# Slots of the expert loop let in by tables at every wait, instead of at fixed fractions of each stage

## The chip, the core and the metric

The kernel runs on one core of a Trainium2 chip. The metric is the device time of one execution in microseconds (us).

## What is computed

The input x has 512 tokens of 1024 values. Two transformer blocks follow each other. The first mixes an S5 state-space branch and a sliding-window attention branch, the second a sparse attention and a short convolution. Each ends in a PEER layer: for every token 128 of 16384 experts are chosen, and each expert is one row of a table u and one row of a table v.

```python
x = first_block(x, ...)     # norm, w_in, S5 + attention, w_out, then peer_mixer
return second_block(x, ...) # norm, w_in, nsa + conv, w_out, then peer_ffn, last norm
# peer, for each block of 128 tokens, e runs over 8 heads x 16 chosen experts:
a = einsum('cd,ced->ce', xb, u_tab[eb])
w = gb * gelu(a)
out = einsum('ce,ced->cd', w, v_tab[eb])
```

All data are float32.

## The kernel before

**Slots.** The tokens go in tiles of 128 rows, four for the first block (n = 0 to 3) and four for the second (n = 4 to 7). For a tile the PEER layer needs 128 (token, expert) gathers for each of its 128 columns k, so there are 8 x 128 = 1024 slots. Slot s does four things on four engines: GpSimd gathers a row of u and a row of v for each of the 128 tokens (one indirect DMA, L2402); VectorE multiplies and sums the u row with the token (`dot`, L415), ScalarE takes gelu and makes a diagonal of the weight (`weigh`), and TensorE multiplies the v row by that diagonal and adds it up in PSUM (`vmm`, L1724). The ring holds NU = 5 rows of u and NV = 10 of v: the gather of slot s waits for the dot of slot s - 5 and for the vmm of slot s - 10. Its indices come from `top_part` on VectorE, so tile n must have gone through its stages before its slots.

**Stages.** Everything else is a stage of a tile (first block) or of a pair of tiles (second block, a = 4 and a = 6): norm, win (the input projection), qk, mid (attention and S5), branch, route, top; for a pair norm, win, conv, cmp, att, wout, route. Projections read their weights in units of 512 KB, which the queue of SyncE loads into seven slots of `wsl`, in the order of their use; unit k + 7 is loaded when unit k has been used. A unit of the first block is two matmuls of 128x512 (L1804), one of a pair eight matmuls of 128x256 (L2098) or four of 128x280.

**The order of the work.** Each engine runs one program in order: pieces of stages, and between them slots. `slots(x)` issues all slots below x on that engine. Before, `pace(n, part, f)` calls `slots(place(n, part, f))`, where `place` reads a hand-made scale (`L1_PARTS`, `FIRST_PARTS`, `L2_PARTS`): in a stage the slots lie evenly, the same scale for VectorE, ScalarE and TensorE. From the second block on, the heads of `top_part` are attached to slots of VectorE (`tops`), as are the ends of tiles (`turn_at`, `last_at`). In mid VectorE also paces between the instructions of the scan (the inner `step` of `mid1`). Two places bind stages to slots: the transposes of stage qk of tile n wait in `banks_back` for `fin` of tile n - 2, which follows that tile's last slot, and `att2` waits for `fin` of tile 2.

```python
def place(n, part, f=0.0):
...
def pace(n, part, f=0.0):
    slots(place(n, part, f))
```

## Time and profile before

| What | us |
|---|---|
| Median of 3 runs | 3268.03 |
| Lowest and highest run | 3267.31, 3278.98 |
| Span of the profiled execution | 3270.5 |
| TensorE busy in it | 2451.9 |
| VectorE busy in it | 2294.5 |
| ScalarE busy in it | 1330.3 |

The span runs from the first to the last instruction of the profiled execution. No other time is given for that execution, so its span stands for it; it is 2.5 us above the median of the runs. Rows of the view by windows give, for a stretch, the busy time of each engine with its number of instructions, then the granted TensorE clock as a share of full speed, the mean busy share of the 16 DMA engines and what they moved in GB/s. An instruction of TensorE in the profile is half a float32 matmul, so a slot is 8 of them there, and 4 in the listings of the order below.

### The profile page before, as it was taken

The numbers are of one execution on the slowest core, as the hardware profiler recorded it, in microseconds if no ns is written. First come the engines' busy times: TensorE is split into PE (matmuls) and PEld (weight loads), VectorE is DVE, ScalarE is ACT, GpSimd is POOL, SyncE is SP. The second block draws the span as 40 slices with busy tenths as digits, with TensorE's granted clock in tenths as the row PEclk, the third lists the DMA queues.
The fourth block names the chain that finished last, engine by engine and source line by source line (L and its number), as shares of the span: only waits on it lengthen the run. The fifth ranks groups of instructions, "written<-read, shape, count | busy, mean of one in ns | idle before, by whom it ended". The sixth has DMA issues, their size and how long they took to land.

```text
span 3270.5 us, 40585 instructions
## 1 busy us (share of the span) xinstructions
PE 2451.9 (75%) x14052; PEld 1038.4 (32%) x14052; DVE 2294.5 (70%) x5529; ACT 1330.3 (41%) x3602; POOL 1134.4 (35%) x1038
## 2 busy tenths in 40 slices
PE   8969779786797777968787859868988655555555
PEld 3433333223332233335442426423434211111111
DVE  8439793878839787385875595887866777777644
ACT  2114432444414444243483343468834433333222
POOL 0012342324414243242343343344433444443432
PEclk9979879887798987989888979888888777777777
DMA  8899999999999999999999999999999999999997
GB/s 255 310 361 415 417 400 386 404 405 416 413 380 415 414 410 414 377 391 389 379 389 392 392 407 397 401 420 419 401 418 405 404 420 419 417 414 415 418 419 322
DMA packets 214057, 1295.01 MB, mean 396 GB/s; under 512 B 26934, under 2 KB 30294, under 8 KB 82776
## 3 DMA queue, kind: packets, MB, share of 16 engines
q0 software_dynamic: 148320, 1076.50, 81.1%
q1 hardware_dynamic: 64860, 213.81, 17.1%
q8 instruction: 110, 1.80, 0.2%
q10 hardware_dynamic: 672, 2.12, 0.2%
q14 instruction: 95, 0.78, 0.1%
HBM read 1289.62 MB, written 2.71 MB: 395 GB/s over the span
## 4 chain that ended last, share of the span: by engine, by line
PE 37%; DMA 23%; DVE 20%; issue 10%; POOL 4%; ACT 4%; POOLq 0%; ACTq 0%; DVEq 0%
PE ps L1724 11%; PE ps L1804 10%; DMA ring<-in_k_uv,idx 9%; DMA ring<-in_k_vu,idx 9%; DVE ring L415 8%; PE ps L2098 6%; POOL ring L2402 4%; DMA wsl<-in_k_wu 4%; PE ps L2108 2%; DVE big L470 2%; ACT L1251 1%; PE ps L1979 1%; PE ps L1781 1%; ACT diag L1251 1%; PE ps L1935 1%
## 5 line engine op out<-in xcount | busy, mean ns | idle before, releaser
L1724 PE MATMUL ps<-ring,diag 64*64 64x512 f32 x8192 | 1253.5, 737 | 486.1 <-ACT diag L1251 453.3
L415 DVE CUSTOM_DVE_ANT_0 ring<-ring,xn 128x1024 f32<-128x1024 f32 x1024 | 1239.9, 1221 | 458.4 <-DMA ring<-in_k_vu,idx 238.4
L2402 POOL DMA_INDIRECT ring<-in_k_vu,idx x514 | 563.7, 1097 | 1127.2 <-DVE aw L415 651.4
L2402 POOL DMA_INDIRECT ring<-in_k_uv,idx x510 | 564.6, 1107 | 934.3 <-DVE aw L415 621.8
L1724 PEld LDWEIGHTS ps<-ring,diag 64*64 64x64 f32 x8192 | 308.4, 157 | 1241.3 <-ACT diag L1251 715.1
L1251 ACT ACTIVATE aw<-aw 128x2 f32<-128x2 f32 x512 | 103.6, 202 | 1005.8 <-DVE aw L415 1004.4
L1251 ACT ACTIVATE diag<-gid,aw 128x64 f32<-128x64 f32 x1024 | 311.9, 342 | 334.8 <-PE ps L1724 318.8
L1251 ACT ACT_TABLE_LOAD x339 | 434.9, 1283 | 22.4 <-issue 10.4
L1804 PE MATMUL ps<-wsl,xT 128*128 128x512 f32 x896 | 425.3, 622 | 19.0 <-DMA wsl<-in_k_wu 14.7
L1251 ACT ACTIVATE gid<-ident,gate 128x64 f32<-128x64 f32 x1024 | 292.4, 332 | 0.0
L1804 PEld LDWEIGHTS ps<-wsl,xT 128*128 128x128 f32 x896 | 168.0, 196 | 275.7 <-issue 239.4
L2098 PE MATMUL ps<-pers,wsl 128*128 128x256 f32 x896 | 211.8, 390 | 4.7 <-DVE pers L1202 3.7
L2098 PEld LDWEIGHTS ps<-pers,wsl 128*128 128x128 f32 x896 | 168.1, 193 | 72.8 <-issue 51.6
L1979 PE MATMUL ps<-pers,rowB 128*128 128x64 f32 x192 | 43.5, 421 | 68.9 <-DVE rowB L758 48.4
L415 DVE DVE_READ_ACCUMULATOR2_ANT aw<- 128x1 f32 x1024 | 84.6, 83 | 0.0
L1251 ACT ACTIVATE big<-ps 128x512 f32<-128x512 f32 (+4 forms) x58 | 30.4, 541 | 122.6 <-PE ps L1804 89.6
L1979 PEld LDWEIGHTS ps<-pers,rowB 128*128 128x128 f32 x192 | 41.6, 328 | 79.1 <-issue 79.1
L2108 PE MATMUL ps<-wsl,pers 128*128 128x512 f32 (+1 forms) x128 | 52.9, 562 | 11.4 <-DMA wsl<-in_k_wu 9.9
L1804 PE MATMUL ps<-wsl,fin 128*128 128x512 f32 x128 | 60.9, 622 | 0.1
L470 DVE TENSOR_TENSOR big<-big 128x512 f32<-128x512 f32 x68 | 47.0, 692 | 19.3 <-ACT big L1251 17.1
L2258 PE MATMUL ps<-pers 128*128 128x64 f32 x320 | 49.1, 304 | 15.0 <-DVE pers L1123 15.0
L1781 PE MATMUL ps<-ident,xr 128*128 128x128 f32 x144 | 26.2, 334 | 41.8 <-DVE xr L474 29.8
(266 smaller groups left out, 2118.6 us busy)
## 6 DMA issues: line engine op xcount, KB each, us to landing
wsl<-in_k_wu SPq DMA_DIRECT2D x342, 512.0 KB
wsl<-in_k_wmod SPq DMA_DIRECT2D x40, 512.0 KB
ring<-in_k_vu,idx POOLq DMA_INDIRECT x514
ring<-in_k_uv,idx POOLq DMA_INDIRECT x510
ring<-in_k_wmod SPq DMA_DIRECT2D x8, 512.0 KB, 10.1
wsl<-in_k_wu SPq DMA_DIRECT2D x8, 280.0 KB
hres<-in_x SPq DMA_DIRECT2D x4, 512.0 KB, 4.8
pers<-L1d POOLq DMA_DIRECT2D x8, 256.0 KB, 13.2
```

The source lines that it names most:

```text
L415: V(v.tensor_tensor_reduce(u_row(s), u_row(s), xn[:, n % 3, :], 1.0, 0.0, ALU.mult, ALU.add, aw[:, b, k:k + 1]), ("dot", s))
L470: return v.tensor_tensor(out, a_, b_, op)
L1251: return a.activation(out, in_, f, **kw)
L1724: r = t.matmul(PA[half][64 * q:64 * q + 64, :], diag[64 * half:64 * half + 64, s % (2 * PAIR), :], v_row(s)[64 * half:64 * half + 64, 512 ...
L1781: r = t.transpose(PS[bank][:, at + j * 128:at + (j + 1) * 128], s_, ident[:, :])
L1804: r = t.matmul(PS[bank][:, 0:nn], lhsT(kk_), wsl[:, at % NWS, j, 0:nn], start=(kk_ == 0 and not offset), stop=(kk_ == nk - 1))
L1935: x = t.matmul(PS[2 + b][:, 256 * h + 128 * z:256 * h + 128 * z + 128], BT[32 * j:32 * j + 32, 4 * z + c, :], uT[32 * j:32 * j + 32, c, :] ...
L1979: x = t.matmul(PS[4 + h // 8][:, 64 * (h % 8):64 * (h % 8) + 64], PT1[:, r, 128 * k:128 * k + 128], v1[:, (n + 1 + k) % 2, 64 * g:64 * g + ...
L2098: r = t.matmul(PS[banks[c // 2]][:, 256 * (c % 2):256 * (c % 2) + 256], wsl[:, at % NWS, i, 128 * c:128 * c + 128], XT[:, kk_, :], start=( ...
L2108: r = t.matmul(PS[banks[j]][:, 0:nn], left(kk_)[:, 128 * j:128 * j + 128], wsl[:, at % NWS, i, 0:nn], start=(kk_ == 0), stop=(kk_ == nk - 1))
L2258: r = t.matmul(PS[4 + br][:, 64 * h:64 * h + 64], PT2[:, k % 2, at:at + 128], vsn[:, m, 128 * br + 64 * g:128 * br + 64 * g + 64], start=( ...
L2402: Q(p.indirect_dma_start(out=both_rows(s), out_offset=None, in_=tab, in_offset=bass.IndirectOffsetOnAxis(ap=idx[:, n % 2, k:k + 1], axis=0 ...
```

## The change

`place`, `pace` and the scales are gone. Each of the three engines has a table, and a count of the places it has passed. `step()` stands where `pace` stood; `hold(mark)` is `step()` and then the wait, and it takes the place of nearly every wait of the stages. At pass p the engine issues all slots whose entry in the running sum of its table is at most p. New are also a wait of ScalarE ahead of its squares in qk, `hold("perm", n - 2)`, and lower bounds on VectorE's slot ahead of two stage pieces. The tables hold 1034 numbers each; one line of one is shown.

```diff
+V_STEPS = (
+    71, 3, 0, 13, 0, 0, 1, 1, 3, 2, 2, 2, 3, 2, 1, 3, 2, 5, 0, 3, 1, 5, 1, 4, 0, 4, 1, 1, 3, 2, 1, 1, 4, 1, 2, 4, 1,
...
+TOPS_4 = 566
...
+def bisect(order, passed):
+
+    return sum(at <= passed for at in order)
...
-            def pace(n, part, f=0.0):
-                slots(place(n, part, f))
+            def step():
+
+                V.passed += 1
+                slots(bisect(order, V.passed))
+
+            def hold(*mark):
+                step()
+                V.wait_ge(*mark)
...
             def win1(n):
                 for b in range(8):
-                    pace(n, "win", b / 8)
+                    step()
                     if b < 6:
-                        top(n - 1, b + 2, lambda f: place(n, "win", (2 * b + 1.8 * f) / 16))
-                    pace(n, "win", (2 * b + 1.5) / 16)
+                        top(n - 1, b + 2)
+                    step()
                 gates(n - 1, 7)
...
             def mid1(n):
                 for g in range(4):
-                    at = [13 * g]
-
-                    def step():
-                        at[0] += 1
-                        here = V.here
-                        pace(n, "mid", at[0] / 54)
-                        V.stage(here)
-                    pace(n, "mid", at[0] / 54)
+                    step()
                     att_scores(n, g, step)
...
-                V.wait_ge("lnr_p", n)
+                hold("lnr_p", n)
+                slots(128 * (n - 2) if n > 1 else 4 * n)
...
+                if later:
+                    slots(TOPS_4)
...
             def qk_squares(n):
                 S.stage("qk")
-                S.wait_ge("we", n, 3)
+                if n >= 2:
+                    hold("perm", n - 2)
+                hold("we", n, 3)
...
             def win2(a):
                 for k, at, b, u, nk, nn in of_pair(a, "win"):
-                    pace(a, "win", k / 24)
+                    step()
                     T.stage("win")
-                    T.wait_ge("unit", at)
+                    hold("unit", at)
```

No matmul, transfer or vector instruction is added or taken away; the order of the stage pieces among themselves, and of the slots among themselves, stays on each engine. What moves is how they are interleaved. In the listings `ps<-ring,diag 64x512` (L1724, after the change L1815) is the vmm, four to a slot.

**TensorE, projection win of the pair of tiles 4 and 5.** Before, from the transposes ahead of it (`x8` of 128x256 is one unit, `x4` of 128x280 as well):

```order
L1781 MATMUL ps<-ident,big 128x128 x8
L1724 MATMUL ps<-ring,diag 64x512 x8
L2098 MATMUL ps<-pers,wsl 128x256 x8
L1724 MATMUL ps<-ring,diag 64x512 x8
L2098 MATMUL ps<-pers,wsl 128x256 x8
L1724 MATMUL ps<-ring,diag 64x512 x4
L2098 MATMUL ps<-pers,wsl 128x256 x8
```

And now the whole projection, up to the matmul of the convolution's norm:

```order
L1878 MATMUL ps<-ident,big 128x128 x8
L1815 MATMUL ps<-ring,diag 64x512 x8
L2195 MATMUL ps<-pers,wsl 128x256 x64
L2205 MATMUL ps<-wsl,pers 128x280 x16
L2195 MATMUL ps<-pers,wsl 128x256 x96
L1815 MATMUL ps<-ring,diag 64x512 x12
L2235 MATMUL ps<-big,ones 128x256 x4
```

Before, one or two slots stood behind each unit; now the 24 units stand in one piece, with no slot between them. It is the same for the pair of tiles 6 and 7.

**VectorE, stage mid of tile 2, from the copy of the turned scores to the start of the next group.** `ISA ring,aw` with `ISA aw` is one dot. Before:

```order
L758 COPY rowB<-ps 128x512
L415 ISA ring,aw<-ring,xn 128x1024
L415 ISA aw 128x1
L470 TENSOR_TENSOR big<-big,pers 128x512
L470 TENSOR_TENSOR big<-fin,pers 128x512
L415 ISA ring,aw<-ring,xn 128x1024
L415 ISA aw 128x1
L470 TENSOR_TENSOR big<-big 128x512
L470 TENSOR_TENSOR big<-big,pers 128x512
L415 ISA ring,aw<-ring,xn 128x1024
L415 ISA aw 128x1
L470 TENSOR_TENSOR big<-fin,pers 128x512
```

And now:

```order
L840 COPY rowB<-ps 128x512
L495 ISA ring,aw<-ring,xn 128x1024
L495 ISA aw 128x1
L556 TENSOR_TENSOR big<-big,pers 128x512
L556 TENSOR_TENSOR big<-fin,pers 128x512
L495 ISA ring,aw<-ring,xn 128x1024
L495 ISA aw 128x1
L556 TENSOR_TENSOR big<-big 128x512
L556 TENSOR_TENSOR big<-big,pers 128x512
L556 TENSOR_TENSOR big<-fin,pers 128x512
L556 TENSOR_TENSOR big<-big 128x512
L495 ISA ring,aw<-ring,xn 128x1024
```

There are fewer dots among the same stage pieces. Counted from `uT` to `av` (the whole of qk and mid), VectorE did 58, 60 and 60 slots beside tiles 1, 2 and 3; now it does 45, 48 and 47.

**TensorE, end of the projection win of tile 2 and start of qk.** Before:

```order
L1801 MATMUL ps<-big,ones 128x512
L1804 MATMUL ps<-wsl,xT 128x512 x4
L1724 MATMUL ps<-ring,diag 64x512 x8
L1804 MATMUL ps<-wsl,xT 128x512 x4
L1724 MATMUL ps<-ring,diag 64x512 x4
L1781 MATMUL ps<-ident,xr 128x128 x4
```

Now:

```order
L1898 MATMUL ps<-big,ones 128x512
L1901 MATMUL ps<-wsl,xT 128x512 x8
L1815 MATMUL ps<-ring,diag 64x512 x72
L1848 MATMUL ps<-big,ident 64x512 x4
L1815 MATMUL ps<-ring,diag 64x512 x12
L1878 MATMUL ps<-ident,xr 128x128 x4
```

The slots that no longer lie inside the stages stand in one row ahead of qk, 18 and 3 of them around the turning of tile 0's result (`ps<-big,ident 64x512`), for which qk's transposes wait.

Slots of VectorE that lie beside the other stretches, counted in the same way, before and now:

| Stretch (VectorE) | before | now |
|---|---|---|
| branch and route, `av` to `QT`, tiles 1, 2, 3 | 15, 15, 15 | 18, 18, 18 |
| win of pair 4, `xT` to `cm` | 33 | 9 |
| win of pair 6, `xT` to `cm` | 32 | 6 |
| att of pair 4, `a_nm` to `o1` | 33 | 29 |
| att of pair 6, `c_end` to `o1` | 86 | 69 |
| wout of pairs 4 and 6, `onT` to `h` | 11, 18 | 8, 8 |
| route of pairs 4 and 6, `h` to `q_e` | 14, 24 | 14, 16 |

## Rows read from the trace of the kernel before

**Rows 1.** Page, busy tenths in 40 slices of the span; GB/s moved.

```profile
DVE  8439793878839787385875595887866777777644
PEclk9979879887798987989888979888888777777777
DMA  8899999999999999999999999999999999999997
GB/s 255 310 361 415 417 400 386 404 405 416 413 380 415 414 410 414 377 391 389 379 389 392 392 407 397 401 420 419 401 418 405 404 420 419 417 414 415 418 419 322
```

**Rows 2.** Page, DMA: the gathers' queue, and the units' issues.

```profile
q0 software_dynamic: 148320, 1076.50, 81.1%
...
wsl<-in_k_wu SPq DMA_DIRECT2D x342, 512.0 KB
```

**Rows 3.** Windows from 2568.6, slots 752 to 1008: all engines; then L415 alone.

```profile
2568.60:3216.10 647.50, 362.77 (x2068) 86.62 (x2072) 449.24 (x1063) 216.22 (x717) 273.33 (x258) 0.76 1.01 418
...
2568.60:3216.10 647.50, 314.06 (x512) 0.76 1.01 418
```

**Rows 4.** Windows: all between the first and the last slot.

```profile
226.40:3242.00 3015.60, 2252.71 (x12722) 937.11 (x12722) 2157.98 (x5200) 1277.24 (x3489) 1122.56 (x1018) 0.84 1.00 406
```

**Rows 5.** Windows: win of pairs 4 and 6; then L1724 alone.

```profile
1439.10:1569.30 130.20, 120.08 (x656) 75.02 (x648) 73.43 (x192) 40.42 (x116) 37.36 (x34) 0.96 1.01 381
1953.40:2066.70 113.30, 113.06 (x616) 72.73 (x620) 74.87 (x201) 41.08 (x113) 36.36 (x33) 1.00 1.00 398
...
1439.10:1569.30 130.20, 37.53 (x296) 8.74 (x288) 0.96 1.01 381
1953.40:2066.70 113.30, 33.34 (x264) 7.83 (x268) 1.00 1.00 398
```

**Rows 6.** Chain that ended last, in order of time, in win of pair 4.

```profile
1440.07 3.65 PE ps L2098 x16
...
1459.43 30.48 DMA wsl<-in_k_wu
```

**Rows 7.** Timeline of GpSimd's queue there, with idle time before the instruction.

```profile
1496.01 0.93 POOL L2402 DMA_INDIRECT ring<-in_k_vu,idx  x1 [14.27 <-PE ps L1724]
```

**Rows 8.** Windows: qk and mid of tiles 1, 2, 3; then L415 alone, tile 2.

```profile
339.80:492.90 153.10, 107.12 (x714) 51.08 (x714) 134.03 (x247) 65.83 (x198) 63.99 (x58) 0.79 1.00 407
736.70:892.60 155.90, 109.66 (x774) 53.72 (x766) 137.58 (x252) 67.56 (x203) 67.75 (x60) 0.79 1.01 415
1139.70:1291.90 152.20, 108.98 (x742) 51.86 (x734) 136.85 (x252) 67.57 (x203) 66.96 (x60) 0.80 1.00 412
...
736.70:892.60 155.90, 73.28 (x120) 0.79 1.01 415
```

**Rows 9.** Windows: branch and route of tiles 1, 2, 3; then L1724 alone, tile 2.

```profile
492.90:581.30 88.40, 83.41 (x288) 32.69 (x288) 28.98 (x50) 20.86 (x55) 17.10 (x15) 0.94 0.99 388
892.60:981.10 88.50, 82.97 (x288) 32.68 (x288) 28.94 (x50) 19.49 (x50) 16.80 (x15) 0.94 0.97 381
1291.90:1380.50 88.60, 82.98 (x288) 32.67 (x288) 28.99 (x50) 19.52 (x50) 17.23 (x16) 0.94 0.96 382
...
892.60:981.10 88.50, 18.20 (x120) 3.70 (x120) 0.94 0.97 381
```

**Rows 10.** Windows: att, wout, route of pair 4; att, wout, route of pair 6.

```profile
1643.90:1734.70 90.80, 70.04 (x468) 37.33 (x464) 58.35 (x149) 68.96 (x178) 38.22 (x33) 0.84 0.98 392
1748.90:1792.40 43.50, 43.29 (x152) 15.64 (x156) 18.98 (x31) 7.33 (x28) 11.39 (x10) 0.94 0.98 383
1792.40:1847.80 55.40, 50.26 (x268) 30.78 (x260) 26.05 (x45) 19.62 (x52) 19.63 (x16) 0.94 0.97 384
2165.80:2389.50 223.70, 187.70 (x1088) 83.68 (x1092) 164.04 (x414) 173.09 (x371) 91.91 (x86) 0.82 1.00 412
2411.80:2470.40 58.60, 51.58 (x228) 18.18 (x228) 32.64 (x64) 15.24 (x50) 20.78 (x19) 0.94 1.01 417
2470.40:2539.20 68.80, 59.43 (x316) 34.15 (x320) 47.82 (x104) 30.98 (x82) 24.83 (x23) 0.88 0.99 394
```

More of the change, by code:

```diff
@@ L778, in mid1 @@
                     s5_out(n, g, step)
-                pace(n, "mid", 53 / 54)
+                step()
                 s5_y(n, 3)
@@ L975, in win2 @@
             def win2(a):
-                pace(a, "win", 0.0)
+                step()
                 V.stage("win")
@@ L1137, in att2 @@
                 for k in range(count):
-                    pace(a, "att", k / (count + 3))
+                    step()
                     bias_max(k)
@@ L1143, in att2 @@
                         ends(k - 4)
-                pace(a, "att", (count + 2) / (count + 3))
+                step()
                 turned(count - 2)
@@ L1617, in att2 @@
                 for k in range(count + 2):
-                    pace(a, "att", k / (count + 3))
+                    step()
                     S.stage("att")
@@ L1773, in slots, with step, hold @@
                 T.stage(back)
-            def pace(n, part, f=0.0):
-                slots(place(n, part, f))
+            def step():
+                T.passed += 1
+                slots(bisect(order, T.passed))
+            def hold(*mark):
+                step()
+                T.wait_ge(*mark)
             def turn(srcs, bank, *marks, at=0):
@@ L1982, in mid1 @@
                     T(x, ("a_pv", n, g))
-                pace(n, "mid", 52 / 54)
+                step()
                 s5y(n, 3)
@@ L2261, in att2 @@
                 for k in range(count + 3):
-                    pace(a, "att", k / (count + 3))
+                    step()
                     if k < count:
```

716 lines of the change are left out of this document (354 added, 362 removed), and 84 rows, old and new, of tables (A_STEPS, T_STEPS, V_STEPS).

## Prediction

> **What bounds the kernel now.** I read the page first, for which engine is full at which time; then windows over the stages, then the chain and the waits. On the page the DMA share is full in nearly every slice from the fourth to the last, while no computing engine is, and the rate varies between 377 and 420 GB/s [rows 1]. Where only slots run, the rate is 418 GB/s and a slot takes 647.5 / 256 = 2.53 us, with VectorE busy 69% and TensorE 56% [rows 3]. A slot moves 1076.5 MB / 1024 = 1.051 MB, a unit of weights 0.524 MB [rows 2], so at 418 GB/s they cost 2.515 and 1.254 us. From the first slot to the last, 3015.6 us at 406 GB/s [rows 4] are 2929 us of transfers at 418 and 87 us in which the transfers were **starved**. The change moves no byte, so the time changes only by starved time. That is the quantity I follow: in a stretch, its time less slots x 2.515 less units x 1.254; for the kernel before, time x (1 - rate / 418).
>
> The first 226 us, in which tile 0 is made ready, have no slots in either kernel, and behind slot 740 the order on VectorE is the same in both. Neither counts.
>
> **Where it starves before, and why.** The ring gives VectorE five gathers of lead and TensorE ten. So transfers starve when an engine has stage work for longer than that lead, and no weights to ask for.
>
> Win of the pairs: 130.2 us at 381 and 113.3 us at 398 GB/s [rows 5], starved 11.5 and 5.4. TensorE is the full engine there (120.08 and 113.06 us busy). In the chain a unit takes 3.65 us [rows 6], though its transfer takes only 1.25.
>
> Mid of tiles 1 to 3: 407, 415, 412 GB/s [rows 8], starved 4.0 + 1.1 + 2.2 = 7.3. VectorE is busy 88 to 90%: the transfers set the pace with little to spare. Branch and route of these tiles: 388, 381, 382 GB/s [rows 9], starved 6.3 + 7.8 + 7.6 = 21.7; TensorE is busy 94%. Att, wout and route of the pairs: starved 5.6 + 3.6 + 4.5 + 3.2 + 0.1 + 3.9 = 21 [rows 10].
>
> **The change, part by part.**
>
> *The two projections in one piece.* TensorE's stage work is 120.08 - 37.53 = 82.6 us for pair 4 and 113.06 - 33.34 = 79.7 for pair 6 [rows 5]; with the two slots around it, 85 and 82 us. No vmm lies between the units, and the gather of slot s waits for the vmm of s - 10. That this bites is seen before: the gather queue stood 14.27 us for TensorE while TensorE waited in this stage [rows 7]. In the order of the change VectorE does 9 slots beside pair 4's projection, as many as the ring allows. The transfers are then 9 x 2.515 + 24 x 1.254 + 2.5 us (the bias tables, 1 MB, that SyncE loads there) = 55. Starved: 30, before 11.5. For pair 6 VectorE does 6 slots; I count 7.5, half of what the ring can fetch ahead of them: 18.9 + 30.1 = 49, starved 33, before 5.4. Together **+46**. Bounds: if all five gathers in flight at the start still have to move, 12.5 us less in each; if TensorE also waits for weights behind the bias tables (a load of 30.48 us in the chain, [rows 6]) and the emptied ring needs a gather's time to start again, some 12 us more in each. So +21 to +70.
>
> *Mid.* VectorE's stage work is 137.58 - 73.28 = 64.3 us and a dot 73.28 / 60 = 1.221 us [rows 8]. With 45, 48 and 47 slots instead of 58, 60 and 60, VectorE needs 119.2, 122.9 and 121.7 us, the transfers 113.2, 120.7 and 118.2. VectorE becomes the bound. It cannot be busy all the time, as scores, exponentials and transposes go through TensorE and ScalarE; slots at every wait fill part of that. I take 96% busy, between 100% and the 88% of before: 124.2, 128.0 and 126.8 us, starved 26.9, before 7.3: **+20**. At 100% it is 12 (+4), at 88% it is 61 (+54).
>
> *Branch and route.* 18 slots beside the stage instead of 15. TensorE's stage work is 82.97 - 18.20 = 64.8 us and a slot 1.21 [rows 9]; it keeps 15 slots there, so 83 us, which took 88.5 before. I leave the 88.5. The transfers are 18 x 2.515 + 32 x 1.254 = 85.4, starved 3.1 in each, before 21.7 in all: **-12**, between -22 and 0.
>
> *The other stretches of the pairs* [rows 10]. Fewer slots beside the same work. Att of pair 4: 29 slots are 72.9 us; VectorE has 18 us of stage, 35 of dots and some 22 of heads of `top_part` that now fall here (135 us for about 15 heads in [rows 3]), 76 in all; taken as 84, starved 11. Wout of both pairs: 8 units x 3.65 and the spreading of a row, 34 and 35 us against 30.1 of transfers, starved 4 + 5. Route: 53 us against 45.2, and 56 against 50.3, starved 8 + 6. Att of pair 6: TensorE 187.70 less 16 slots x 1.2 is 168.5, transfers 173.5; taken as 180, starved 6.5. Sum 40.5, before 21: **+19**, between -10 and +45.
>
> *At nothing.* Slots that no longer lie in the stages run in one row ahead of qk and att, at the transfers' pace. Win of tiles 1 to 3: a unit there is two matmuls, and the 39 and 48 slots of tiles 2 and 3 with 32 units are 138 and 161 us of transfers, more than any engine's work. ScalarE's new wait for `perm` and VectorE's lower bounds ask for slots that are behind them in the tables; what waits behind ScalarE's (its squares, then its gelus) waits for VectorE's `fin` through qk's transposes anyway. If that cover were gone, the three slots between the two, 7.5 us, would show in a mid.
>
> Sum: 46 + 20 - 12 + 19 = **+73 us**. Against the span of 3270.5 that is 3343; the median stands 2.5 below the span, so **3340 us**.
>
> *How starving is judged.* In win of pair 4 the engines' share is 1.01 although they move only 381 GB/s [rows 5]. I judge by the rate. Judged by the share, nothing starved there before, the kernel would lose the 17 us more, and the sum would be 3357. The Trainium skill (Perfetto Trace Analysis, Identifying the Most-Contended Engine) says to judge DMA by its use of bandwidth, since the occupancy of 16 engines misleads. The trace agrees in one way: the share does not fall in the slices at 377 GB/s.
>
> **Rivals.**
>
> *Refunded elsewhere, faster.* The two projections cost what I say, but slots at every wait end the starving outside them: of 87 us before, 17 lay in the two projections, so 70 lie elsewhere. If all of it goes, the time is 3268 + 46 - 70 = 3244. It decides at 70 - 46 - 16 = 8: faster only if less than 8 us is left. For it: the waits are many and short, and the old scale was even where the work is not. Against it: in mid VectorE's own work exceeds the transfers even without an idle moment.
>
> *The same by a balance.* Half of the 70 and the lower price of the projections: 3268 + 21 - 35 = 3254, or with the full price 3279. This is also the case in which the tables do little, since every engine waits for the gathers anyway.
>
> *TensorE's clock.* The granted clock is 0.79 in mid, 0.82 in att of pair 6, 1.00 in win of pair 6, where the engine is never idle [rows 5, 8, 10]; 1.00 is the level of 2.4 GHz, the lower one is 1.2. If bunched stage work held the upper level in more stretches, branch would starve no more (-9), att would lose what I gave it (-15) and mid VectorE's idle time (-16): 3340 - 40 = 3300. The Trainium skill (TensorE: Matmul & The Clock Gate, Part 1 and its practical note) holds that activity lifts the clock and that bunching matmuls keeps it up. Against it: between the bunches TensorE now has still less to do, and mid is as loose as before.
>
> *Idle VectorE.* Mid stays at 88% busy (+34 more) and the emptied ring starts slowly (+20): 3394. For it: order alone doesn't shorten a chain over three engines.
>
> **How the numbers follow.** Chances: my forecast 0.58, idle VectorE 0.12, clock 0.08, the balance 0.10, the refund 0.12. A measurement of this kernel tells 0.5%, 16 us, from no change. Slower by more is the first three, 0.78; within it 0.10; faster by more 0.12. The range 3262 to 3395 leaves out most of the refund and a little above; the forecast's own range is 3300 to 3380.
>
> **What would show it.** In the profile after: two stretches of some 85 us with TensorE full, no L1815 in them, GB/s near 260 instead of 381 and 398, and long waits of the gather queue for TensorE; mid in 124 to 128 us at 390 GB/s with VectorE over 93% busy; branch near 88 us at 400; rows of pure slots at 418 ahead of qk of tiles 2 and 3 and of att. I am wrong if the rate stays over 350 through the projections, or if the rest of the stretches reach 418 all through.

## The result and the profile after

The changed kernel takes 3353.75 us (median of 4 runs, 3349.08 to 3355.81), the kernel before 3267.67 us beside it (4 runs, 3263.53 to 3278.98). The ratio is 1.0252, with a 95% interval of 1.0236 to 1.0268: 2.5% slower. The profiled run has a span of 3351.6 us, 81 us more than before, and a granted clock of 0.845.

The first view is the page: the busy share of the DMA engines in tenths, in 40 slices of the span, and GB/s.

```profile
DMA  8899999999999999979999997999998999999998
GB/s 253 313 371 399 364 394 416 398 419 385 401 416 414 411 385 398 401 233 419 412 373 388 420 361 275 404 412 419 419 376 337 420 418 419 416 413 412 418 419 332
```

Before, no slice between the fourth and the last was under 377 GB/s [rows 1]. Now there are three dents, at 233, at 275 and at 337, and the share of the DMA engines shows only 7 instead of 9 in two of them. The next view is windows (us, then busy time and count of TensorE, its weight loads, VectorE, ScalarE and GpSimd, the granted clock, the DMA share, GB/s): all between the first and the last slot, then win of pairs 4 and 6; behind the dots the same two for L1815 (`vmm`) alone.

```profile
226.40:3325.20 3098.80, 2248.10 (x12720) 929.56 (x12722) 2163.44 (x5198) 1246.72 (x3470) 1073.52 (x1017) 0.84 0.98 395
...
1401.40:1481.80 80.40, 78.44 (x368) 67.28 (x372) 17.12 (x34) 10.64 (x28) 4.72 (x4) 1.00 0.77 240
1974.50:2053.00 78.50, 78.20 (x368) 67.39 (x372) 19.97 (x53) 10.55 (x25) 3.62 (x3) 1.00 0.65 217
...
1401.40:1481.80 80.40, 1.39 (x16) 0.56 (x20) 1.00 0.77 240
1974.50:2053.00 78.50, 1.42 (x16) 0.60 (x20) 1.00 0.65 217
```

The busy time of the engines between the first and the last slot is that of before [rows 4] within 6 us for TensorE and VectorE. The bytes are the same too. What grew is time at less than 418 GB/s: 3098.8 x (1 - 395 / 418) = 171 us from these rounded rates, and 167 us summed over the stretches, against 87 before. That is +80 us of starved time, nearly the whole of the 83 us by which this stretch grew. Win of pair 4 went from 381 to 240 GB/s and win of pair 6 from 398 to 217 [rows 5]; 16 matmuls of L1815, two slots, are all that is left in each, at the ends. GpSimd's queue says who held the gathers (start, duration; in brackets the idle time before and what ended it):

```profile
1409.78 0.94 POOL L2499 DMA_INDIRECT ring<-in_k_uv,idx  x1 [1.56 <-DVE aw L495]
1482.30 0.94 POOL L2499 DMA_INDIRECT ring<-in_k_uv,idx  x1 [71.59 <-PE ps L1815]
...
1981.40 0.94 POOL L2499 DMA_INDIRECT ring<-in_k_uv,idx  x1 [0.30 <-issue]
2053.47 1.44 POOL L2499 DMA_INDIRECT ring<-in_k_uv,idx  x1 [71.14 <-PE ps L1815]
```

Twice no gather is issued for 71 us, until TensorE's next `vmm`. The longest wait of this kind was 14.27 us before [rows 7]. Two shorter ones are in the routes of the pairs, where the eight units of wq are one piece too. The windows are wout and route of pair 6, then the wq of pair 4 and that of pair 6 alone; then the timelines of TensorE and of GpSimd, pair 4 first:

```profile
2470.20:2503.50 33.30, 33.30 (x104) 13.78 (x100) 19.63 (x45) 4.51 (x17) 5.65 (x6) 1.00 0.87 332
2503.50:2559.60 56.10, 49.20 (x260) 31.27 (x252) 33.26 (x65) 21.52 (x53) 16.37 (x15) 0.91 0.78 319
...
1736.00:1763.90 27.90, 27.88 (x132) 24.31 (x136) 10.47 (x17) 2.47 (x9) 3.29 (x4) 1.00 0.95 383
2531.00:2558.90 27.90, 27.87 (x132) 24.31 (x136) 11.98 (x25) 1.88 (x7) 3.54 (x4) 1.00 0.60 245
```

```profile
1736.02 27.87 PE L2195 MATMUL ps<-pers,wsl 128*128 128x256 f32 x128 [1.47 <-DVE pers L1283]
...
2531.03 27.86 PE L2195 MATMUL ps<-pers,wsl 128*128 128x256 f32 x128 [1.58 <-DVE pers L1283]
```

```profile
1765.71 0.94 POOL L2499 DMA_INDIRECT ring<-in_k_vu,idx  x1 [21.04 <-PE ps L1815]
...
2560.74 0.94 POOL L2499 DMA_INDIRECT ring<-in_k_vu,idx  x1 [22.37 <-PE ps L1815]
```

Wout and route of pair 6 ran at 417 and 394 GB/s before [rows 10]. The two pieces are alike, 28 us of TensorE and a wait of the gather queue of 21 and 22 us, but not in what they cost: 383 GB/s in pair 4 and 245 in pair 6. Beside the first, SyncE's queue moved 3.7 MB of weights and the gathers 7.0 MB, beside the second 1.0 MB and 5.8 MB; in pair 6 only two more units were issued from there on. So a piece starves the transfers for what neither the ring nor the weights fill; no run changed the weights alone. The next windows are mid of tiles 1, 2, 3, then branch and route of the same tiles, then att of pairs 4 and 6.

```profile
326.40:456.30 129.90, 93.90 (x654) 44.63 (x646) 119.56 (x224) 58.21 (x171) 49.52 (x46) 0.83 0.96 368
722.50:853.00 130.50, 101.61 (x690) 50.69 (x682) 122.78 (x229) 57.30 (x173) 51.38 (x49) 0.78 0.99 393
1140.90:1268.40 127.50, 92.24 (x646) 41.58 (x638) 121.80 (x228) 56.36 (x168) 51.52 (x48) 0.85 0.98 387
456.30:536.40 80.10, 76.07 (x280) 31.71 (x280) 33.34 (x56) 20.79 (x55) 15.93 (x16) 1.00 1.02 414
853.00:933.70 80.70, 76.05 (x280) 31.71 (x280) 33.19 (x56) 20.72 (x55) 17.49 (x16) 1.00 1.00 406
1268.40:1349.80 81.40, 77.81 (x280) 32.62 (x280) 33.16 (x57) 20.81 (x56) 17.08 (x16) 0.98 1.00 404
...
1590.20:1668.60 78.40, 65.17 (x436) 35.28 (x428) 75.36 (x236) 65.53 (x171) 32.56 (x30) 0.87 1.01 411
...
2187.20:2364.10 176.90, 149.38 (x968) 70.08 (x964) 147.91 (x406) 157.85 (x328) 70.67 (x69) 0.93 1.01 416
```

VectorE is busy 92, 94 and 96% in mid (119.56 / 129.9 and so on), 88 to 90% before [rows 8], and the rate fell from 407, 415, 412 to 368, 393, 387 GB/s. Branch and route went the other way, from 388, 381, 382 [rows 9] to 414, 406, 404, and att of the pairs from 392 and 412 [rows 10] to 411 and 416.

Starved time in us by stretch (time x (1 - rate / 418)), before and after:

| stretch | before | after | difference | forecast |
|---|---|---|---|---|
| win of pairs 4, 6 | 11.4 + 5.4 | 34.3 + 37.8 | +55.3 | +46 |
| mid of tiles 1, 2, 3 | 3.9 + 1.1 + 2.2 | 15.5 + 7.8 + 9.4 | +25.4 | +20 |
| branch and route of tiles 1, 2, 3 | 6.3 + 7.8 + 7.5 | 0.8 + 2.2 + 2.7 | -15.9 | -12 |
| att of the pairs | 5.7 + 3.0 | 1.4 + 0.9 | -6.3 | |
| wout of the pairs | 3.6 + 0.1 | 6.8 + 6.8 | +9.9 | |
| route of the pairs | 4.5 + 3.9 | 5.0 + 13.3 | +9.9 | these three +19 |
| all other stretches | 20.8 | 22.3 | +1.5 | 0 |
| sum | 87.2 | 167.0 | +79.8 | +73 |

### The profile page after: what moved, and what is told of

Read it like the earlier page. It is cut to its first block, busy times and chain, and to the rows that moved or that the text cites. A ratio compares the mean times of both kernels' runs of the same rounds, so it can differ in the third digit from the quotient of the medians.

```text
span 3351.6 us, 40566 instructions
## 1 busy us (share of the span) xinstructions
PE 2448.8 (73%) x14052; PEld 1031.3 (31%) x14052; DVE 2301.0 (69%) x5529; ACT 1300.0 (39%) x3583; POOL 1086.3 (32%) x1038
## 4 chain that ended last, share of the span: by engine, by line
DMA 28%; PE 28%; DVE 23%; issue 11%; POOL 5%; ACT 3%; POOLq 0%; ACTq 0%; DVEq 0%
DMA ring<-in_k_uv,idx 13%; DMA ring<-in_k_vu,idx 10%; DVE ring L495 10%; PE ps L1901 9%; PE ps L1815 7%; PE ps L2195 5%; POOL ring L2499 5%; DMA wsl<-in_k_wu 4%; DVE big L556 3%; PE ps L2205 2%; DMA wsl<-in_k_wmod 1%; PE ps L1878 1%; DVE pers L556 1%; ACT diag L1333 1%; ACT L1333 1%
## 5 line engine op out<-in xcount | busy, mean ns | idle before, releaser
L1815 PE MATMUL ps<-ring,diag 64*64 64x512 f32 x8192 | 1303.6, 767 | 706.3 <-ACT diag L1333 673.4
L2499 POOL DMA_INDIRECT ring<-in_k_uv,idx x510 | 547.1, 1073 | 1076.5 <-DVE aw L495 571.5
L2499 POOL DMA_INDIRECT ring<-in_k_vu,idx x514 | 533.1, 1037 | 1115.9 <-DVE aw L495 575.0
L1815 PEld LDWEIGHTS ps<-ring,diag 64*64 64x64 f32 x8192 | 323.7, 162 | 1581.6 <-ACT diag L1333 1052.7
L1901 PE MATMUL ps<-wsl,xT 128*128 128x512 f32 x896 | 415.6, 615 | 32.7 <-DMA wsl<-in_k_wu 29.8
L2195 PE MATMUL ps<-pers,wsl 128*128 128x256 f32 x896 | 194.7, 379 | 6.3 <-DVE pers L1283 3.1
L556 DVE TENSOR_TENSOR big<-ps,big 128x512 f32<-128x512 f32 x16 | 11.1, 691 | 67.4 <-PE ps L1901 67.4
L1333 ACT ACTIVATE rowB<-rowB 128x16 f32<-128x16 f32 x32 | 9.8, 307 | 115.0 <-DVE rowB L560 114.9
L2329 PE MATMUL ps<-pers,big 64*128 64x128 f32 (+3 forms) x128 | 50.9, 521 | 0.4 <-DVE hres L504 0.4
L2098 PE MATMUL ps<-wsl,xn 128*32 128x128 f32 x640 | 29.9, 326 | 25.5 <-DMA wsl<-in_k_wmod 18.6
```

Of the source, the lines that this page charges most:

```text
L556: return v.tensor_tensor(out, a_, b_, op)
L1333: return a.activation(out, in_, f, **kw)
L1815: r = t.matmul(PA[half][64 * q:64 * q + 64, :], diag[64 * half:64 * half + 64, s % (2 * PAIR), :], v_row(s)[64 * half:64 * half + 64, 512 ...
L1901: r = t.matmul(PS[bank][:, 0:nn], lhsT(kk_), wsl[:, at % NWS, j, 0:nn], start=(kk_ == 0 and not offset), stop=(kk_ == nk - 1))
L2098: r = t.matmul(mod_bank(b)[32 * j:32 * j + 32, 0:128], cact[:, 2 * k0 + k, :], w[:, k, 128 * j:128 * j + 128], start=(k0 + k == 0), stop=( ...
L2195: r = t.matmul(PS[banks[c // 2]][:, 256 * (c % 2):256 * (c % 2) + 256], wsl[:, at % NWS, i, 128 * c:128 * c + 128], XT[:, kk_, :], start=( ...
```

## The experiments

Two theories were open. The first: starved time is made stretch by stretch, by how much other work an engine does between two slots, and adds up; so each part of the tables has its price alone, and parts put back give it back. The second: slots move starved time about, and what one stretch loses another refunds, so that the total hangs on the whole order. Each run stood beside the kernel before on the same chip, and its ratio is to that. The starved time is the sum over the same stretches as above.

| run | base | median us (runs) | ratio, 95% interval | starved us |
|---|---|---|---|---|
| changed kernel | | 3353.75 (4) | 1.0252, 1.0236 to 1.0268 | 167 |
| one_piece_in_before | before | 3344.63 (4) | 1.0228, 1.0210 to 1.0247 | 161 |
| proj_alone | before | 3328.01 (4) | 1.0194, 1.0179 to 1.0210 | 140 |
| mid_alone | before | 3274.09 (10) | 1.0026, 1.0013 to 1.0038 | 87 |
| end_alone | before | 3286.76 (4) | 1.0070, 1.0044 to 1.0097 | 100 |
| branch_alone | before | 3256.34 (7) | 0.9964, 0.9950 to 0.9978 | 73 |
| branch_and_att | before | 3259.78 (11) | 0.9983, 0.9974 to 0.9992 | 73 |
| proj_half | changed | 3344.92 (4) | 1.0237, 1.0220 to 1.0254 | 162 |
| proj_spread | changed | 3340.78 (4) | 1.0220, 1.0203 to 1.0237 | 158 |
| proj_lead | changed | 3326.32 (4) | 1.0186, 1.0160 to 1.0212 | 143 |
| proj_as_before | changed | 3310.35 (4) | 1.0128, 1.0107 to 1.0148 | 127 |
| mid_spread | changed | 3338.80 (4) | 1.0225, 1.0204 to 1.0247 | 150 |
| pairs_as_before | changed | 3279.02 (10) | 1.0035, 1.0021 to 1.0049 | 95 |

The runs whose base is the kernel before, other than the first, are written in the changed kernel's code: its three tables are filled with numbers that give the order of before on VectorE, ScalarE and TensorE, but for the part named. No run has the order of before throughout in this code, so what its added waits cost by themselves is inside each of these prices. In these tables entry s is how many more waits an engine passes before it takes slot s; minus lines are the changed kernel's table.

### The projections in one piece

**one_piece_in_before.**

The edits are in `win2` of VectorE, of ScalarE and of TensorE.

```diff
-                pace(a, "win", 5 / 6)
+                slots({4: 375, 6: 538}[a])
...
-                    pace(a, "win", (b + 1) / 6)
+                    slots({4: 366, 6: 532}[a] + min(b, 2))
...
-                    pace(a, "win", k / 24)
+                    if k == 0:
+                        pace(a, "win", 0.0)
```

> The kernel before, with one part of the change alone: in win of pairs 4 and 6 TensorE takes no slot between its 24 units, VectorE 9 and 6 slots beside them, ScalarE 2; the slots left out there follow in a row behind the stage. Theory (transfers starve for what the projection needs of TensorE less what the slots beside it move): the starved time of the two stretches rises from 11.4 + 5.4 us to about 34 + 38 us, as in the changed kernel, and the time from 3268 to about 3323 us (3312 to 3332). Rival (the kernel before has enough starved time elsewhere that gives it back): under 3290 us. Rival (the loss needs the whole of the changed tables, the one piece is harmless by itself): 3268 to 3280 us.

It took 3345 us, 77 more than before and over the range of the theory. Both rivals fall: nothing refunds the piece, and it costs without the rest of the tables. Windows: the row of slots behind the first piece, then the two pieces without their rows:

```profile
1519.00:1599.70 80.70, 44.86 (x284) 11.76 (x276) 60.56 (x159) 28.32 (x92) 34.73 (x32) 0.77 1.00 408
...
1439.40:1519.00 79.60, 79.60 (x380) 67.58 (x376) 12.49 (x33) 10.31 (x23) 1.88 (x2) 0.99 0.68 204
1982.00:2060.00 78.00, 77.78 (x350) 67.65 (x351) 12.72 (x32) 9.80 (x21) 1.68 (x1) 0.98 0.55 175
```

The row behind runs at 408 GB/s, so it is not what costs. The pieces starve 40.8 and 45.3 us, more than in the changed kernel. The count of GpSimd's instructions goes with it: 2 gathers and 1 are issued in these pieces, 4 and 3 in the changed kernel's.

**proj_alone**, run later, puts the changed kernel's places of win, conv and cmp into the kernel before, with the row of slots ahead of att. Entries of TensorE's table from slot 366 on (the 58 is the whole projection):

```diff
 T_STEPS = (
...
-    5, 0, 2, 0, 2, 0, 0, 5, 0, 0, 0, 0, 0, 0, 0, 0,
+    0, 0, 0, 0, 58, 0, 0, 3, 0, 13, 1, 2, 0, 0, 0, 0,
```

> The kernel before in all, but for win, conv and cmp of both pairs, which have the changed kernel's slots at the changed kernel's places (10 and 7 in win of VectorE, none between TensorE's units); the slots left out stand in a row ahead of att, as they do there. Theory: starved time rises by what it rose in these stretches of the changed kernel, 22.8 - 1.6 + 32.5 + 2.1 = 56 us, to 3323 us (3314 to 3332). Against the run that had the row directly behind the piece (3345 us): if that one lost 20 us more because VectorE, TensorE and the ring all had to start up in that row before the stage could go on, this one does not lose them. Rival (the one piece costs 76 us wherever the row stands): 3338 us or more.

```profile
1431.20:1513.70 82.50, 82.50 (x412) 68.56 (x408) 26.75 (x71) 14.04 (x35) 7.22 (x6) 1.00 0.76 247
1960.30:2040.90 80.60, 79.02 (x376) 67.37 (x372) 20.64 (x56) 14.18 (x33) 5.47 (x4) 1.00 0.64 216
```

3328 us against the 3323 expected, and not the 3338 of the rival. The pieces starve 33.7 and 38.9 us with 6 and 4 gathers issued in them. In the profiled run, the fastest of the four, starved time is up by 53 us, 3320.52 us in all. So the projections alone, put as they stand in the changed kernel, explain 1.9 of its 2.5%. Against it the pieces of one_piece_in_before starve 7.1 and 6.4 us more, with four and three gathers fewer: 13.5 of the 17 us between the two medians.

Why one piece lets out more gathers than another can be counted in the traces. The gather of slot s waits for the `vmm` of s - 10, and TensorE does none in the piece, so the gathers end at TensorE's slot plus ten:

| Piece | slots of TensorE ahead of it | gathers end at | out when the window begins | issued in it |
|---|---|---|---|---|
| changed kernel, pairs 4, 6 | 346, 527 | 356, 537 | 352, 534 | 4, 3 |
| one_piece_in_before | 362, 528 | 372, 538 | 370, 537 | 2, 1 |
| proj_alone | 366, 531 | 376, 541 | 370, 537 | 6, 4 |

In proj_alone TensorE takes four and three slots more ahead of its first unit, and just so many gathers more go out in the piece.

### Slots put back into the projections

**proj_spread** and **proj_half** let 20 and 24 slots, or half as many, back in; a helper moves them from the row behind (first pass, last pass, pass at which the row stands, slots).

```diff
+def moved(order, lo, hi, end, by):
+    was = [sum(at <= p for at in order) for p in range(end + 1)]
+    now = [min(was[end], was[p] + by * min(max(p - lo, 0) / max(hi - lo, 1), 1)) for p in range(end + 1)]
+    out = list(order)
+    for s in range(was[lo], was[end]):
+        out[s] = next(p for p in range(lo, end + 1) if s + 1 <= now[p])
+    return out
...
 order = list(accumulate(T_STEPS))
+order = moved(order, 977, 1036, 1073, 20)
+order = moved(order, 1227, 1284, 1299, 24)
```

> The changed kernel, with 20 slots more (pair 4) and 24 more (pair 6) let in evenly over the units of win on TensorE and ScalarE, and beside it on VectorE; they are taken from the rows of slots that follow, so that nothing else in the order moves. Theory (the count of slots beside the projection sets what starves): the two stretches starve about 11 and 5 us instead of 34.3 and 37.8, the time falls from 3354 by about 55 to 3299 us (3290 to 3308). Rival (the loss is in what follows, an emptied ring or the row of slots behind, and comes back in another place): over 3335 us.

> As the run with the slots spread over both projections, but with half as many, 10 and 12 slots more. Theory: a slot more costs TensorE 1.2 us and gives the transfers 2.515 us, so the stretches starve 34.3 - 10 x 1.3 = 21 and 37.8 - 12 x 1.3 = 22 us; the time is about 3354 - 29 = 3325 us, in the middle between all and none. Rival (a threshold: it is enough that TensorE lets a vmm in now and then, so that the ring goes on): near 3300 us, like the full number. Rival (the ring has to be full at both ends of the piece, so that half gives nothing): over 3340 us.

Both came out wrong: 3341 and 3345 us. Of 55 us 13 came back, and from half the slots 9. The theory, that the number of slots beside the projection sets the price, falls in this form. In proj_spread, win of pair 4 holds 29 slots and still runs at 305 GB/s; that is its window, and under it the window of pair 6, TensorE's timeline at two places and GpSimd's at the end of the piece:

```profile
1401.80:1536.40 134.60, 105.49 (x528) 71.84 (x532) 54.37 (x130) 26.90 (x83) 25.05 (x25) 0.91 0.87 305
1987.10:2105.50 118.40, 112.98 (x584) 73.64 (x588) 70.68 (x192) 35.93 (x103) 34.19 (x30) 0.97 0.95 364
```

```profile
1452.71 4.10 PE L2221 MATMUL ps<-wsl,pers 128*128 128x280 f32 x8 [10.40 <-DMA wsl<-in_k_wu]
...
1533.51 3.69 PE L1831 MATMUL ps<-ring,diag 64*64 64x512 f32 x16 [15.14 <-ACT diag L1347]
```

```profile
1536.30 0.94 POOL L2515 DMA_INDIRECT ring<-in_k_uv,idx  x1 [16.19 <-PE ps L1831]
```

The helper added as many slots on TensorE as on VectorE, and TensorE's program was some 3 to 10 slots behind VectorE's at the end of win. From 1425 us on nearly every gather went out only after the `vmm` of ten slots earlier: GpSimd waited for PE L1831. At the end the engines waited for each other: VectorE had to end its slots before its own work, for want of a gather, and TensorE waited 15.14 us for a diagonal. That one did not want for a dot. ScalarE, which makes it, has a stage piece ahead of it in its program, and stood there for VectorE's work behind those slots:

```profile
1529.86 1.71 ACT L1347 ACTIVATE big<-big,cols 128x256 f32<-128x256 f32 x4 [31.01 <-DVE big L568]
```

**proj_lead** and **proj_as_before** keep the number of slots nearly and change who leads, on TensorE and on ScalarE. Entries of TensorE's table from slot 348 on (minus the changed kernel, first plus proj_lead, second proj_as_before):

```diff
 T_STEPS = (
...
-    3, 0, 58, 0, 0, 3, 0, 13, 1, 2, 0, 0, 0, 0, 1, 0, 0, 0, 5, 0,
+    3, 0, 2, 2, 2, 2, 3, 2, 2, 3, 2, 2, 2, 3, 2, 2, 2, 3, 2, 2,
...
+    3, 0, 12, 2, 4, 0, 2, 2, 3, 2, 2, 2, 3, 2, 0, 4, 3, 0, 4, 0,
```

> The run with the slots spread over both projections again, the same 20 and 24 slots more on VectorE, but TensorE up to 5 slots further at the same place of pair 4 (376 instead of 366 to 373 at the end of win) and 3 of pair 6, ScalarE up to 10 and 6. New theory (the number alone is not enough: VectorE has to end its 29 slots before its own work on the projection, and the ring gives it the last of them only after TensorE's vmm of ten slots earlier; a TensorE that lags makes the two engines wait for each other behind the piece, 15 us of waiting for the diagonal there): win of pair 4 takes 115 us or less instead of 134.6 and starves under 20 instead of 36.5, pair 6 under 12 instead of 15.4; the time is 3315 to 3325 us instead of 3341. Rival (number and lead both do not matter, the loss is the small packets of the bias tables and the wait for the unit behind them): win of pair 4 still starves over 30, the time is 3335 us or more.

> The changed kernel, with the tables of win, conv and the start of cmp of both pairs laid out in the proportions of the kernel before on all three engines, so that TensorE is ahead of VectorE and this ahead of ScalarE as it was there: 26 slots in win of pair 4 and 28 of pair 6. Theory (number and lead together): the two stretches starve about 15 and 7 us, what follows some 3 us more than now; of the 55 us about 45 come back, 3309 us (3302 to 3320). Rival (the state of the ring and the order before the projection matter as much): over 3330 us.

Windows: win of pairs 4 and 6 of proj_lead, then of proj_as_before.

```profile
1394.90:1529.00 134.10, 112.81 (x560) 73.72 (x560) 54.41 (x130) 28.64 (x88) 29.05 (x29) 0.91 0.96 339
1975.50:2087.20 111.70, 109.78 (x584) 71.46 (x588) 70.64 (x192) 36.33 (x103) 30.12 (x30) 1.00 1.00 406
```

```profile
1400.70:1519.70 119.00, 107.92 (x560) 72.56 (x560) 48.32 (x115) 28.43 (x88) 29.88 (x26) 0.96 0.99 362
1966.50:2077.90 111.40, 111.14 (x600) 72.38 (x600) 70.21 (x192) 36.91 (x104) 33.53 (x30) 1.00 1.01 407
```

proj_lead took 3326 us, a microsecond above what was expected of it. Pair 6 is as the new theory has it: the same 30 slots starve 3.2 us instead of 15.4. Pair 4 is not: it still takes 134 us, and starves 25.2 instead of under 20; TensorE waits 13.9 us there for one unit. proj_as_before, with the order of the three engines as it was before, took 3310 us where 3309 were expected; pair 4 starves 15.9 us and pair 6 3.0. So of a projection both count: the number of slots beside it, and that the programs of TensorE and ScalarE have them as early as VectorE's. The two engines were moved together, so which of them counts is not shown apart. Nor does all of it come back: att of pair 4 starves 1.4 us in the changed kernel, but 7.3, 7.4 and 7.8 in proj_spread, proj_lead and proj_as_before, where the slots put back are missing from the row ahead of it.

### The other parts alone

**mid_spread** and **mid_alone.**

```diff
 order = list(accumulate(V_STEPS))
+order = moved(order, 473, 553, 748, 12)
+order = moved(order, 123, 203, 288, 12)
+order = moved(order, 297, 377, 464, 12)
```

The lines above are mid_spread's on VectorE; ScalarE and TensorE have three of their own. Mid_alone, entries of VectorE's table from slot 28 on (slot 30 is the first of mid in tile 1):

```diff
 V_STEPS = (
...
-    3, 2, 1, 1, 4, 1, 2, 4, 1, 1, 3, 2, 1, 1, 4, 1,
+    2, 0, 4, 4, 0, 4, 1, 1, 3, 2, 1, 1, 4, 1, 2, 4,
```

> The changed kernel, with 12 slots more let in evenly over qk and mid of each of the tiles 1, 2 and 3, on all three engines (57, 60, 59 instead of 45, 48, 47), taken from the rows ahead of qk and of norm that follow. Theory (VectorE's own work, 64 us and 1.22 us a dot, exceeds what 45 to 48 slots need of transfers, so transfers starve): the three stretches take some 30 us longer less 15 to 20 each, starve 2 to 4 us each instead of 15.5, 7.8, 9.4, and the time falls by 20 to 26 us to about 3331 us. Rival (it is the places of the slots, between every two waits, and not their number): the starved time stays, the time is within 5 us of 3354.

> The kernel before in all, but for mid of tiles 1, 2 and 3, which have the changed kernel's slots at the changed kernel's places (some 12 fewer each); they stand in a row behind route. Theory: starved time rises by 20 to 25 us, as in the changed kernel, to 3290 us (3284 to 3297). Rival (mid loses only because TensorE lags behind VectorE in the whole changed kernel): 3268 to 3278 us.

mid_spread gave back 15 us by the medians and 9 by the ratios, less than expected; its three mids starve 9.6, 2.6 and 4.4 us. mid_alone costs 8 us, where 20 to 25 were expected; by the number its rival holds. Its windows, mid of tiles 1, 2, 3, and branch and route of tile 1:

```profile
336.20:465.70 129.50, 92.03 (x646) 42.24 (x638) 120.58 (x224) 57.66 (x168) 49.87 (x46) 0.84 1.00 395
732.10:866.40 134.30, 99.05 (x702) 49.58 (x694) 124.22 (x230) 59.03 (x173) 53.72 (x49) 0.81 1.00 397
1139.10:1270.00 130.90, 100.32 (x670) 47.80 (x662) 123.85 (x230) 58.94 (x173) 55.26 (x49) 0.79 0.98 389
465.70:550.20 84.50, 78.81 (x272) 30.98 (x272) 28.94 (x51) 20.76 (x54) 17.20 (x15) 0.98 0.99 400
```

In place the three mids starve 7.2, 6.6 and 9.2 us, 16 more than before. The branches behind them, with the old places, starve 7.4 us less in all. That is a refund of the kind that the first theory denies, and a small one. The rest of the refund is 2 to 4 us here and there in stretches whose order is unchanged, which is what single profiles scatter by. Tile 1 starves 7 us here and 15.5 in the changed kernel, where TensorE enters mid five slots behind VectorE instead of three; whether that doubles it was not tried apart. So it is not shown why mid costs 25 us in the changed kernel and 8 alone.

**end_alone** gives wout and route of pair 6 the changed kernel's places. The entries of TensorE's table from slot 697 on are the changed kernel's; the 20 at slot 714 is the eight units of wq:

```diff
 T_STEPS = (
...
+    0, 22, 0, 0, 0, 2, 0, 0, 0, 0, 0, 0, 0, 0, 3, 0, 3, 20, 6, 0, 7, 0, 0, 0, 0,
```

> The kernel before in all, but for wout and route of pair 6 with the changed kernel's slots at its places: 25 instead of 45 on VectorE, and one on TensorE among the eight units of wq. Theory (the same case as the two projections, a projection in one piece): starved 6.8 + 13.3 us instead of 0.1 + 3.9, +16 us, 3284 us (3277 to 3290). Rival (so late in the program the row of slots behind it gives it back): 3265 to 3274 us.

```profile
2492.89 0.94 POOL L2492 DMA_INDIRECT ring<-in_k_vu,idx  x1 [22.38 <-PE ps L1808]
```

3287 us, +20.5 against the +16 expected, with the same wait of 22.4 us as in the changed kernel: a projection in one piece once more, which the prediction had priced at 6 + 5 us without seeing it.

**branch_alone.** Entries of VectorE's table from slot 84 on; the plus line is what the changed kernel has from slot 64 on, its branch of tile 1:

```diff
 V_STEPS = (
...
-    2, 0, 1, 0, 1, 1, 0, 1, 0, 1, 0, 2, 1, 7,
+    4, 2, 0, 2, 1, 3, 0, 4, 2, 4, 0, 2, 0, 6,
```

> The kernel before in all, but for branch and route of tiles 1, 2 and 3, which have the changed kernel's slots at the changed kernel's places (18 instead of 15 on VectorE, 13 to 15 on TensorE, in the waits for stage results). Theory (those waits, 2.7, 1.5, 0.6, 2.0 and 0.7 us of TensorE in tile 2 before, are filled): each of the three takes 81 us instead of 88.5 and moves 3 slots more, starved time falls from 21.7 to about 6 us, the time from 3268 to 3252 us (3246 to 3259). Rival (the gain came from the neighbouring stages, which ran with fewer slots): 3264 us or more.

3256 us, where 3252 were expected: a version that beats both kernels, the one before by 0.36% (0.22 to 0.50%). Its mechanism is another than the one expected. First windows of the kernel before, of ten microseconds in route of tile 2, then GpSimd's and VectorE's timeline there:

```profile
955.00:965.00 10.00, 8.02 (x31) 3.75 (x32) 7.73 (x13) 3.50 (x9) 3.30 (x3) 0.66 0.71 267
```

```profile
958.34 1.68 POOL L2402 DMA_INDIRECT ring<-in_k_vu,idx  x1 [11.29 <-DVE aw L415]
```

```profile
944.01 0.69 DVE L470 TENSOR_TENSOR hres<-ps,hres 128x512 f32<-128x512 f32 x1 [7.96 <-PE ps L1804]
...
952.10 0.69 DVE L470 TENSOR_TENSOR hres<-ps,hres 128x512 f32<-128x512 f32 x1 [6.25 <-PE ps L1804]
```

The gathers waited for a dot, their lead of five used up, while VectorE itself waited 7.96 and 6.25 us for TensorE's projection and had no slot to fill that with. Slots at those waits remove it. Windows of branch and route of tiles 1, 2, 3 in branch_alone:

```profile
493.00:572.90 79.90, 76.05 (x280) 31.72 (x280) 33.18 (x56) 21.04 (x57) 17.24 (x16) 1.00 1.01 408
886.70:971.50 84.80, 75.96 (x280) 31.80 (x280) 33.15 (x56) 20.53 (x56) 15.03 (x16) 1.00 1.01 406
1283.20:1370.10 86.90, 79.13 (x280) 32.78 (x280) 33.00 (x55) 20.54 (x56) 15.69 (x17) 0.96 1.01 405
```

They starve 7.1 us instead of 21.6, as expected. But only one of the three takes 80 us: TensorE still waits in the others. Its work shrank too, from 83 us to 76, 76 and 79, with 14 slots instead of 15 and the clock at 1.00, 1.00 and 0.96 instead of 0.94 [rows 9]; how much of the gain is due to that was not tried apart.

**branch_and_att** adds the changed kernel's att of the pairs to that.

> The kernel before with both parts in which the changed kernel starved less: branch and route of tiles 1 to 3, as in the run with these alone (3256 us), and att of both pairs with the changed kernel's places (28 and 68 slots instead of 33 and 86; the rest in a row behind att). Theory: the two att stretches starved 4.3 and 2.0 us less in the changed kernel, so 3250 us (3244 to 3256), the lowest of all. Rival (att gained there only because it began with a full ring after a row of pure slots): the same as with branch alone, 3254 to 3260 us.

3260 us: by the number the rival holds, by its reason it does not. Att of pair 4 starves 5.0 us less than before without a row of slots ahead of it. That of pair 6 starves 0.9 more, and other stretches with an unchanged order 4 to 5 more. But a row goes with the same gain: in proj_alone, with the old places in att and the row ahead of it, att of pair 4 starves nothing instead of 5.7 us. The edit, entries of VectorE's table from slot 426 on:

```diff
 V_STEPS = (
...
-    3, 3, 2, 0, 0, 0, 0, 6, 0, 0, 11, 2, 2, 0, 2, 3, 2, 0, 0, 0,
+    4, 0, 5, 0, 0, 4, 0, 0, 0, 0, 6, 4, 0, 3, 0, 0, 6, 0, 1, 0,
```

**pairs_as_before** keeps the changed kernel for the tiles 0 to 3 and has the order of before from norm of pair 4 on. VectorE's entries from slot 340 on:

```diff
 V_STEPS = (
...
-    0, 1, 0, 5, 3, 0, 3, 3, 0, 0, 0, 0, 0, 0, 0, 0, 13, 1, 0, 0, 2, 0,
+    0, 1, 0, 0, 0, 0, 0, 0, 0, 0, 0, 0, 0, 0, 0, 0, 0, 0, 0, 0, 0, 5,
```

> The changed kernel up to norm of pair 4, from there on the order of the kernel before on VectorE, ScalarE and TensorE; the 19 slots between the two stand in a row ahead of norm. Theory (starved time adds up stretch by stretch and is not given back): what the first four tiles lose and win in the changed kernel, +3.2 +25.4 -15.9 -2.1 = +10.6 us of starved time, is all that is left against the kernel before: 3279 us (3272 to 3287). Rival (a loss in the pairs that comes from the changed first part, such as the state in which it leaves the ring): over 3300 us.

3279 us, to the microsecond. Nearly all of the loss lies in the pairs.

**What follows.** The four parts alone add up: 1.94 + 0.26 + 0.70 - 0.36 = 2.54%, and the whole change costs 2.52%. The projections of pairs 4 and 6 carry three quarters of it. That the sums agree to 0.02% is luck in part. Each price is known to 0.1 to 0.3% only, and alone they are about 63, 8, 23 and -12 us, where the same stretches of the changed kernel starve 55, 25, 16 and -16 us more: the differences cancel. So the first theory holds for the projections and for the whole, with the amendment on the lead. Between neighbours some of the second is true: 7 us come back behind mid, and some 6 us go to and fro between win and att of pair 4.

## Why the prediction was right, and where its terms were off

**The time.** 3340 us was forecast, between 3300 and 3380, and 3354 came. The projections, mid, and branch with route went the way forecast. The total is closer than its terms, of which the projections and mid were 9 and 5 us too low, and branch and the pairs' other stretches 4 and 5 too high.

**The bound and the measure.** Following starved time was right: the bytes and the busy time of TensorE and VectorE stayed, and +80 us of starved time is the +81 us of span.

**The projections, +46 forecast, +55 measured, within its bounds.** The stretches are as described, TensorE full and no L1815 inside, but the sum took two sizes wrong. TensorE was done in 80.4 and 78.5 us, not 85 and 82. And I counted the bytes of 9 and 7.5 slots into the pieces, where GpSimd issued 4 gathers and 3; the other ones were under way or done when the piece began. For pair 6 the transfers were 217 x 78.5 / 418 = 41 us instead of 49. The count that matters is TensorE's slot plus ten, less the gathers already out, and not VectorE's slots; so 240 and 217 GB/s came instead of "near 260".

**Mid, +20 forecast, +25 measured.** I took VectorE as busy 96%; it was 92, 94 and 96%. Times of 124.2, 128.0 and 126.8 us were forecast, 129.9, 130.5 and 127.5 came. Tile 1 carries most of the excess. And its price alone is 8 us, so the term was right in place and too large as a cause.

**Branch and route, -12 forecast, -16 measured.** I left the 88.5 us as they stood, since TensorE "keeps 15 slots there, so 83 us". It took 80 to 81 us: 14 slots of 0.97 us instead of 15 of 1.21, and a clock of 1.00. The window is tile 2 of the changed kernel, L1815 alone:

```profile
853.00:933.70 80.70, 13.53 (x112) 3.50 (x112) 1.00 1.00 406
```

The reason that I gave, more slots beside the stage, was not the one either. The transfers in this stretch were 80.7 x 406 / 418 = 78 us and not 85.4, before 88.5 x 381 / 418 = 81; what starved tile 2 was the lead of five on VectorE.

**The pairs' other stretches, +19 forecast, +13.5 measured, a sum of two errors.** Att was forecast to starve 11 + 6.5 us and starved 1.4 + 0.9; TensorE's work in pair 6 fell from 187.70 to 149.38 us over the stretch; 28 of these 38 us are its `vmm`, of 71 slots instead of 86, and the clock rose from 0.82 to 0.93. Wout was forecast at 9 and starved 13.6. Route of pair 6 was forecast at 6 and starved 13.3: I treated it as a stage with fewer slots and did not see that wq had become a piece of its own, though TensorE's table shows it, with 20 waits passed in one entry. That of pair 4 is one too and starved 5.0 us where I had 8.

**What I laid at nothing** held: the stretch with win of tile 3 and the row of slots ahead of its qk ran at 416 GB/s, the row ahead of att of pair 4 at 419, and the other stretches came to +1.5 us.

**The rivals.** The refund fell: of 70 us elsewhere 22 went, in branch and att, and 45 came. The balance fell with it, and idle VectorE too. The clock was half right: it rose in branch (0.94 to 1.00) and in att of pair 6 (0.82 to 0.93), and stayed 0.84 over the whole, and the time of 3300 us did not come. The Trainium skill (TensorE: Matmul & The Clock Gate, Part 1) holds that dense runs of matmuls keep the clock up. The trace agrees in branch and in att of pair 6. In the two projections the clock was 0.96 and 1.00 before and is 1.00 now, and in mid it moved little (0.79, 0.79 and 0.80 to 0.83, 0.78 and 0.85). No run changed the clock alone, so what it is worth is not shown.

**Judging by rate.** The share of the DMA engines in win of pair 4 went from 1.01 to 0.77 while the rate went from 381 to 240 GB/s. The Trainium skill (Perfetto Trace Analysis, Identifying the Most-Contended Engine) has DMA judged by bandwidth; the trace agrees, since the share lost a quarter where the rate lost more than a third.

## What to carry to other kernels

Where transfers are the bound and a ring gives them a fixed lead, look for the longest stretch in which one engine takes nothing from the ring, on each engine for itself; a rate table by stage shows it, and the wait list of the queue that issues the transfers names the engine. Slots at an engine's waits helped here while that engine waited for others, and did nothing for the engine that was full: the full one needs the slots between its units. All engines behind it need them as early in their programs as the engine in front, or a full ring and a stage piece make them wait for each other. How many transfers a piece still lets out can be counted beforehand: the full engine's slot plus the depth of its ring, less what is already out. What else is left to load beside the piece seems to lower its price. Price parts of an order in place, then run each alone: here the four parts summed to 2.54% against 2.52%, but one of them cost a third of what its own stretch showed, and others made up for it.
